# Summing the indexer heads with diagonal matmuls into PSUM

### Which function is being tuned?

```python
logits = jnp.einsum('bthd,bsd->btsh', qib, k_idx).astype(jnp.float32) * idx_scale
iscore = jnp.einsum('btsh,bth->bts', jax.nn.relu(logits), wb.astype(jnp.float32) * w_scale)
iscore = jnp.where(causal[None], iscore, -jnp.inf)
_, sel = lax.top_k(iscore, topk)       # 256 keys per query, of 32 indexer heads of width 64
```

### What was edited?

The ReLU results are kept in bf16 instead of f32. Ahead of each block, VectorE multiplies the identity by each head's column of signs, which gives 32 diagonal matrices in bf16, in one buffer `dg`. TensorE multiplies each head's ReLU result by its diagonal matrix and accumulates over the 32 heads in PSUM banks 4 and 5; the accumulation of a head is issued behind the scores of the next one. VectorE moves the sum out of PSUM once per half, and the context mask is added in that move for the first half.

```diff
--- before.py
+++ after.py
@@ -802,7 +802,9 @@
             acc = AA.get([128, 2048], F32)
             work = AA.get([128, 2048], F32)
             distm = AA.get([128, 2048], F32)
-            rbuf = [AA.get([128, 1024], F32) for _ in range(2)]
+            rbuf = [AA.get([128, 1024], BF16) for _ in range(2)]
+            dg = AA.get([128, 32, 128], BF16)
+            bdg = buf("dg")
             scb = [AA.get([128, 2048], F32) for _ in range(2)]
             Pb = [AA.get([128, 2048], BF16) for _ in range(2)]
             PT = [AA.get([128, 16, 128], BF16) for _ in range(2)]
@@ -829,8 +831,21 @@
             rctr = [0]
             QB = [(0, 896.0, 1024, 7)] + [(128 + 128 * j, 1024.0 + 128 * j, 1024 + 128 * (j + 1), 8 + j) for j in range(8)]
             for qb, (tok0, cst, Sk, dkb) in enumerate(QB):
+                for hh in range(32):
+                    P.op("dve", lambda h, hh=hh, qb=qb: h.tensor_scalar(out=dg[:, hh, :], in0=ident, scalar1=wsgn[:, qb, hh:hh + 1], scalar2=None, op0=ALU.mult),
+                         r=[bwi, bconst], w=[bdg] if hh == 0 else (), pw=[bdg] if hh else ())
                 halves = [(0, 1024)] + ([(1024, Sk - 1024)] if Sk > 1024 else [])
                 for (k0, kn) in halves:
+                    nch = (kn + 511) // 512
+
+                    def acc_mm(hh, ri, k0=k0, kn=kn):
+                        for s0_ in range(0, kn, 512):
+                            sn = min(512, kn - s0_)
+                            ab = 4 + s0_ // 512
+                            P.op("pe", lambda h, hh=hh, ri=ri, s0_=s0_, sn=sn, ab=ab: h.matmul(bank(ab)[:, 0:sn], lhsT=dg[:, hh, :], rhs=rbuf[ri][:, s0_:s0_ + sn],
+                                                                                        start=(hh == 0), stop=(hh == 31)),
+                                 r=[brb[ri], bdg], w=[bPS[ab]] if hh == 0 else (), pw=[bPS[ab]] if hh else (), sig=True)
+                    prev = None
                     for hh in range(32):
                         c, hf = hh // 2, hh % 2
                         pbase = 2 * (rctr[0] % 2)
@@ -844,20 +859,21 @@
                                 bank(bi)[:, 0:sn], lhsT=yaT[hf * 64:(hf + 1) * 64, c, tok0:tok0 + 128],
                                 rhs=kiT[hf * 64:(hf + 1) * 64, k0 + s0_:k0 + s0_ + sn], start=True, stop=True),
                                 r=[bqi[qb], bkiT], w=[bPS[bi]])
-                        rbs = [bPS[pbase + i] for i in range((kn + 511) // 512)]
+                        rbs = [bPS[pbase + i] for i in range(nch)]
                         P.op("act", lambda h, lps=lps, ri=ri, kn=kn, hh=hh, qb=qb: h.activation(out=rbuf[ri][:, 0:kn], in_=lps, func=AF.Relu,
                                                                                            scale=wabs[:, qb, hh:hh + 1]),
                              r=rbs + [bwi], w=[brb[ri]])
-                        if hh == 0:
-                            P.op("dve", lambda h, ri=ri, kn=kn, k0=k0, qb=qb: h.tensor_scalar(out=acc[:, k0:k0 + kn], in0=rbuf[ri][:, 0:kn],
-                                                                                          scalar1=wsgn[:, qb, 0:1], scalar2=None, op0=ALU.mult),
-                                 r=[brb[ri], bwi], pw=[bacc])
-                        else:
-                            P.op("dve", lambda h, ri=ri, kn=kn, k0=k0, qb=qb, hh=hh: h.scalar_tensor_tensor(
-                                out=acc[:, k0:k0 + kn], in0=rbuf[ri][:, 0:kn], scalar=wsgn[:, qb, hh:hh + 1], in1=acc[:, k0:k0 + kn],
-                                op0=ALU.mult, op1=ALU.add), r=[brb[ri], bwi, bacc], pw=[bacc])
-                P.op("dve", lambda h: h.tensor_scalar(out=acc[:, 0:1024], in0=acc[:, 0:1024], scalar1=ctxm, scalar2=None, op0=ALU.add),
-                     r=[bacc], w=[bacc])
+                        if prev is not None:
+                            acc_mm(*prev)
+                        prev = (hh, ri)
+                    acc_mm(*prev)
+                    aps = psum[:, 4 * 512:4 * 512 + kn]
+                    abufs = [bPS[4 + i] for i in range(nch)]
+                    if k0 == 0:
+                        P.op("dve", lambda h, aps=aps, kn=kn: h.tensor_scalar(out=acc[:, 0:kn], in0=aps, scalar1=ctxm, scalar2=None, op0=ALU.add),
+                             r=abufs, pw=[bacc])
+                    else:
+                        P.op("dve", lambda h, aps=aps, kn=kn, k0=k0: h.tensor_copy(out=acc[:, k0:k0 + kn], in_=aps), r=abufs, pw=[bacc])
                 d0 = dkb * 128
                 P.op("dve", lambda h, d0=d0: h.tensor_tensor(out=acc[:, d0:d0 + 128], in0=acc[:, d0:d0 + 128], in1=cmask, op=ALU.add),
                      r=[bacc], w=[bacc])
```

### What did one profiled run look like?

One profiled execution on the slowest core, in us unless ns is written; L12 is line 12 of the kernel. 1 busy time (PEld: TensorE's weight loads), 2 busy tenths in 40 slices (PEclk: granted clock), 3 DMA queues, 4 the chain that ended last, 5 costly groups with the idle time before them and its releaser, 6 DMA issues.

```text
span 12796.0 us, 133609 instructions; the slowest of 8 cores (12640.3 to 12796.0 us)
## 1 busy us (share of the span) xinstructions
PE 8458.5 (66%) x53887; PEld 5280.6 (41%) x54064; DVE 3894.6 (30%) x4819; ACT 1860.7 (15%) x2792; POOL 693.2 (5%) x433
## 2 busy tenths in 40 slices
PE   1343936677689822322224327896799999989999
PEld 0132814444456511111111114685466666654444
DVE  0033020220000166666776673222233333320000
ACT  0033100000000122322223220001211111110000
POOL 0000000000000000000000001100011111100000
PEclk7676958888899855555555557998899999999999
DMA  8934449999986500000000006985688888879998
GB/s 101 126 70 86 59 64 113 118 119 120 116 110 94 102 0 0 0 0 0 0 0 0 0 0 87 118 128 126 78 85 87 84 87 83 88 101 236 234 237 213
DMA packets 1883250, 1112.29 MB, mean 87 GB/s; under 512 B 1017712, under 2 KB 1816048, under 8 KB 1862544
## 3 DMA queue, kind: packets, MB, share of 16 engines
q0 software_dynamic: 1655504, 692.35, 49.7%
q1 hardware_dynamic: 197184, 375.72, 9.8%
q10 hardware_dynamic: 29952, 35.66, 0.8%
HBM read 1699.93 MB, written 96.04 MB: 140 GB/s over the span
## 4 chain that ended last, share of the span: by engine, by line
PE 54%; DVE 19%; DMA 10%; another core or an unknown queue 6%; ACT 5%; issue 4%; DVEq 0%; SPq 0%; ACTq 0%; POOL 0%; POOLq 0%
PE psum L1059 19%; PE psum L538 12%; PE psum L1118 8%; DVE arena L856 4%; DVE arena L868 4%; DVE arena L866 4%; PE psum L546 3%; DMA arena<-ada_w 2%; DVE arena L897 2%; PE psum L1013 2%; ACT arena L900 2%; PE psum L971 2%; PE psum L975 2%; PE psum L920 2%
## 5 line engine op out<-in xcount | busy, mean ns | idle before, releaser
L1059 PE MATMUL psum<-arena 128*128 128x342 bf16 x16512 | 2399.4, 308 | 24.3 <-DMA arena<-w_up 24.3
L1059 PEld LDWEIGHTS psum<-arena 128*128 128x128 bf16 x16512 | 1596.2, 97 | 827.5 <-issue 24.6
L538 PE MATMUL psum<-arena 128*128 128x342 bf16 (+1 forms) x11712 | 1824.4, 319 | 117.8 <-DMA arena<-w_in 117.8
L905 PE MATMUL psum<-arena 128*128 128x128 bf16 x1728 | 207.2, 308 | 1930.8 <-ACT arena L900 1930.8
L538 PEld LDWEIGHTS psum<-arena 128*128 128x128 bf16 x11712 | 1166.9, 100 | 742.1 <-issue 119.3
L1118 PE MATMUL psum<-arena 128*128 128x512 bf16 x5393 | 1204.7, 384 | 130.1 <-DMA arena<-w_down 110.9
L905 PEld LDWEIGHTS psum<-arena 128*128 128x128 bf16 x1728 | 172.9, 141 | 2034.1 <-issue 2034.1
L1118 PEld LDWEIGHTS psum<-arena 128*128 128x128 bf16 x5504 | 542.6, 99 | 792.2 <-issue 157.9
L843 PE MATMUL psum<-arena 64*128 64x512 bf16 (+3 forms) x960 | 442.3, 557 | 230.9 <-ACT arena L848 198.3
L856 DVE SCALAR_TENSOR_TENSOR arena<-arena 128x1024 f32<-128x1024 f32 (+7 forms) x527 | 561.1, 1065 | 71.0 <-ACT arena L848 14.6
L1013 PE MATMUL psum<-arena 128*128 128x256 bf16 x4608 | 512.1, 275 | 53.2 <-DMA arena<-w_out 34.0
(11 more groups left out here) (121 smaller groups left out, 6464.9 us busy)
## 6 DMA issues: line engine op xcount, KB each, us to landing
arena<-w_up POOLq DMA_DIRECT2D x172, 1024.0 KB, 14.8
arena<-gat_d SPq DMA_DIRECT2D x128, 1376.0 KB, 11.7
arena<-w_in POOLq DMA_DIRECT2D x68, 2048.0 KB, 21.8
arena<-ada_w POOLq DMA_DIRECT2D x64, 2048.0 KB, 49.0
arena<-w_down POOLq DMA_DIRECT2D x16, 5504.0 KB, 81.5
arena<-ada_w POOLq DMA_DIRECT2D x16, 4096.0 KB, 61.5
arena<-w_out POOLq DMA_DIRECT2D x16, 2048.0 KB, 24.8
gat_d<-arena SPq DMA_DIRECT2D x86, 256.0 KB, 8.2
```

The costliest lines, as they stand in the source:

```text
L538: P.op("pe", lambda h, kc=kc, pb=pb, t0=t0, tl=tl: h.matmul(bank(pb)[:, 0:tl], lhsT=wslot[sl][:, kc, coff:coff + 128], rhs=hTv[:, kc, t0:t ...
L905: P.op("pe", lambda h, si=si, kb=kb, pb=pb: h.transpose(bank_bf(pb)[:, (kb % 8) * 128:(kb % 8 + 1) * 128], Pb[si][:, kb * 128:(kb + 1) * 1 ...
L1059: P.op("pe", lambda h, kc=kc, pb=pb, t0=t0, tl=tl, sl=sl, gv_=gv_: h.matmul(bank(pb)[:, 0:tl], lhsT=wu[sl][:, kc, gv_, :], rhs=h2T[:, kc, ...
```

### What were the times without the change?

| | |
|---|---|
| two timed runs | 12,788.75 and 13,711.99 us |
| the profiled execution | 12,797.53 us |
| its span, slowest core | 12,796.0 us |
| TensorE busy | 8,458.5 us, 66% |
| VectorE busy | 3,894.6 us, 30% |
| ScalarE busy | 1,860.7 us, 15% |
| mean granted clock of the eight cores | 0.790 to 0.795 |
| first indexer ReLU, last attention exponential start | 4,439.2 us, 7,776.1 us |

### Did it help?

New time over old: 1.023, so slower.

The change made the kernel slower: the ratio of after to before is 1.023, with a 95% interval of 1.017 to 1.029. The shortest execution of the change took 13,073.82 us, that of before 12,788.75. The profiled execution of the change has a span of 13,099.4 us on its slowest core against 12,796.0. The medians over all runs, 13,232.39 and 12,959.73 us, hold executions in which one die ran slower, so they are not compared here.

A forecast was written before the change was run, and what follows sets the result against it. VectorE's accumulate, about 632 us, was taken to bound the indexer; ScalarE at about 541 gains 91, mask additions 7, less about 35 for builds: about 60 off 12,797, or 12,740. It predicted 12,750 us, between 12,680 and 12,930.

The forecast's parts named there:

- the indexer was bound by VectorE's accumulate: Indexer head scoring: VectorE's accumulate takes about 632 us against ScalarE's 508.3 for the ReLUs; a 1,024-key head repeats every 1.39 us.
- the clock would rise: Indexer stages: with no TensorE gap left, as in packed matmuls, granted clock goes from 0.50 to 1.00 for most of each.
- the four matmuls at 1.2 GHz need 1.71 us: Per indexer head at the low clock: four 512-column TensorE matmuls at 0.427 us each, more than the present 1.39.
- the builds would cost about 35 us: 32 diagonal builds on VectorE before each block's first accumulate: some 4 us exposed per block, about 35 in all.
- The way to the other side: Indexer with the clock staying at 1.2 GHz: TensorE's score columns twice, 737 us against 632; with builds about 12,930 us.
- The gain with the clock high: Indexer bound by ScalarE: gain of 91 us, plus 7 from mask additions, less about 35 for builds; about 60 net.
- a handover of 0.06: Indexer bound by ScalarE: 0.06 us added per head, 544 times, to its 508 us, giving about 541.

### Why was the prediction wrong?

It forecast 12,750 us (its own sum gave 12,740), about half a per cent faster, in a range up to 12,930; the kernel became 2.3% slower, its shortest execution 13,074 us, and the profiled execution's span grew from 12,796 to 13,099 us.

- **That the indexer was bound by VectorE's accumulate, and that taking it off leaves ScalarE or TensorE: right.** A head over 1,024 keys had taken 1.39 us with ScalarE waiting for VectorE. After the change ScalarE waits 448.9 us for TensorE's scores: TensorE has become the limit.
- **That the clock would rise, as TensorE would have no gap left: wrong, and this is the step that failed.** The comparison was with packed matmuls at a granted clock of 1.00, but those contract 128 rows, while the scores contract 64. After the change TensorE is busy for 54 of 54 us at 0.50, that is 1.2 GHz. With the scores at full height and nothing else changed, the clock rose to 1.00 behind the first sums of every block, a head took 1.19 us instead of 1.93, and the attention stage 3,346 us instead of 3,633 (before: 3,376). With scores and sums both at half height, TensorE busy for 58.99 of 60 us, the clock stayed at 0.50. Dense matrices in the place of the diagonal ones changed nothing (3,632 us). The Trainium skill's page "TensorE: Matmul & The Clock Gate", in Part 1 on the clock gate, says that the default state is throttled and that activity releases the throttle. By that the clock would have risen; the measurement agrees for the stream at full height and decides against it for the one at half height and for the one that mixes both.
- **That the four matmuls at 1.2 GHz need 1.71 us: too low for this stream.** A head took 1.93 us. Each change between 64-row scores and 128-row sums leaves a weight load of 0.11 us uncovered, twice per head. With all matmuls on 64 rows the load was hidden, a head took 1.70 us and the attention stage 3,537 us, 95 less. The Trainium skill's page "TensorEngine Tiling (Array Packing)", under Key Properties, says that changing the tiling mode drains TensorE; these 0.11 us agree with that.
- **That the builds would cost about 35 us: mis-sized.** TensorE waited 47.0 us for them; 32 builds take 5.29 us at the start of each block, and only the scores of two heads run ahead. The sum counted 4 us per block, and 5.2 were exposed. With the matrices built for the first block alone, the wait was 4.5 us and the attention stage 98 us shorter: the pause for the builds costs more than its own time. In that run the clock was high as the sums began in 21 of 64 blocks. After the change that was so in none of 72: in 23 the clock rose with the first scores, and it fell again during the wait for the builds.
- **The way to the other side, 12,930 us with the clock low, was the right one with too small a price.** It had TensorE's columns twice, 737 us against 632. To those 105 us come 95 for the changes of height and 47 for the builds: 247 of the 257 us by which the attention stage grew. The rest of the 303 us between the two spans lies in stages that the change does not touch.
- **The gain with the clock high was also put too large.** With the scores at full height the attention stage was 30 us shorter than before, not 60. A head took 1.19 us instead of the 1.17 that ScalarE's 1.11 plus a handover of 0.06 had given. No run shows that 0.06: there ScalarE took 2.12 us for two heads and waited 0.26. The builds still cost 43.0 us of waiting, and the sums of each block began at the low clock.

The main cause, outright: the change moves an accumulation that let a head over 1,024 keys pass every 1.39 us on VectorE to a TensorE that stays at 1.2 GHz while it mixes 64-row scores with 128-row sums, and needs 1.93 us. With the scores at full height too and the clock at 2.4 GHz the same number of columns was hidden behind ScalarE, at 1.19 us per head: 287 us of the attention stage lie between the two, 95 of them for the changes of height and 192 for the clock.

### What carries over to other kernels?

Before moving work onto TensorE, price it at the clock that the trace grants in that very stage, and compare with stretches of the same contraction height: a busy engine at half height is no packed engine. Count a weight load for every change of height between neighbouring matmuls, unless the trace shows it covered. With the 32 small VectorE builds taken out, 21 of 64 blocks began their sums at the high clock and four kept it to the end, against none of 72 with the builds. So small preparations belong where TensorE has other work.

### What was not expected of the hardware?

- A stream of 64-row matmuls, busy for 58.99 of 60 us, was granted 0.50; the same columns at 128 rows were granted 1.00, and the clock rose in all 72 blocks though it was low as the sums began.
- A stream that mixes both heights never raised the clock once its sums ran (0 of 72 blocks of the change), but ran at 1.00 where it began high (64 against 42 matmuls in 20 us), in a few blocks to the end; in most it fell back before. What decides between the two is open.
- A change between 64-row and 128-row matmuls keeps the next weights from loading behind the running matmul: 0.11 us each time at 1.2 GHz. Without the two changes per head the attention stage was 95 us shorter, over 544 heads.
- A 128x128 multiply by a column in bf16, out of SBUF, lasted 0.249 us in VectorE's records, against 0.344 out of PSUM; 32 in a row took 5.29 us, one every 0.165.
